# A chunked RWKV-7 recurrence on Trainium2: the triangular inverses from two diagonal blocks of 16 and a corner product, in place of 31 steps over 32 rows

## The chip, the cores and the metric

The kernel runs on one core of one Trainium2 chip, as one program. The metric is the device time of one execution in microseconds (us). Of the kernel before three runs are given, and one execution was taken with the hardware profiler.

## What is computed

The program is a long chain of layers over 256 tokens of width 1024: an attention and gated-MLP layer, expert layers, feed-forward layers, a second attention, and near the end one RWKV-7 time mixing. Only the time mixing is touched. Its core, cut from the reference:

```python
def rwkv7_step(state, inp):
    r_t, w_t, k_t, v_t, a_t, b_t = inp
    sa = jnp.einsum('bhvk,bhk->bhv', state, a_t)
    state = (state * w_t[:, :, None, :] + sa[..., None] * b_t[:, :, None, :]
             + v_t[..., None] * k_t[:, :, None, :])
    return state, jnp.einsum('bhvk,bhk->bhv', state, r_t)

def rwkv7_time_mix(h, mix, ...):
    ...
    seqs = (tm(r_h), tm(w_h), tm(k_h), tm(v_h), tm(-kk), tm(kk * a_h))
    _, y = lax.scan(rwkv7_step, jnp.zeros((B, H, N, N), f32), seqs)
    ...
```

There are 16 heads of 64, and everything is fp32. Written as here, this is 256 dependent steps. The kernel does it in chunks of 32 tokens: within a chunk, what the steps do to each other is a strictly lower triangular 32 x 32 matrix for each head, and the inverse of one minus that matrix takes the place of the 32 steps.

## The kernel before, in words

`wkv` computes the recurrence. The constants: `C` = 32 tokens in a chunk, `CH` = 4 chunks in a tile of 128 tokens, `NT` = 2 tiles, `RH` = 16 heads, `NS` = 32 pairs of tile and head. A chunk sits on 32 of the 128 partitions, so one instruction of VectorE handles four chunks; the 32 pairs lie along the free axis.

Each engine has its own list of instructions, in the order of the code; semaphores tie the lists together. There is no planner. Around the change they do this:

- TensorE transposes the scaled keys (`flip`, L3304), makes the products of keys with keys (`grams`, L3312), sums decays (L3335, L3340), makes the products within a chunk (L3349, two tiles, results in `bank0` to `bank7`), then keys by values (L3358, two tiles), then `w2` (L3366) and `w1` (L3375), which read the inverses `inv`, then `write` (L3387) and the first read of the state (L3423). From there eight steps, one for each chunk, follow each other.
- VectorE masks the grams (L3558: `GA` for the solve, `GK` for L3349), transposes `GA` (L3620), and then inverts. `XT` starts as the identity and holds the transposed inverses of all 128 systems. Step i of 31 multiplies the finished columns with row i of the system (L3625) and adds the products to the later columns (L3627); each is an instruction over (i+1) x (31-i) elements for every partition, and each waits for the one before. After steps 4 and 10 come the masks of `GK`, after step 14 the K products (L3634). A last transpose (L3636) gives `inv` and the signal `solved`. Behind it stand the A products (L3638), L3652 and L3655, and only then the evacuation of a bank of `w2` (L3642).
- ScalarE copies the banks of L3349 (L3511) and those of L3358 (L3515), then its share of the evacuations (L3519).
- SyncE moves parts of L3511's results between partitions (L3249), loads rows of weights (L3252 to L3256), and at the end of the recurrence issues the weights of the next part (L3261); GpSimd clears `XT` before the solve.

TensorE waits before `w2` like this:

```python
            pe.wait_ge(kv_out.sem, CT)
            pe.wait_ge(solved.sem, 1)
            w2(0, 6)
            w1(0, range(CH), 0)
```

`kv_out` counts the eight copies L3515, `solved` the last transpose of VectorE. `C`, `CH`, `RH` and `NS` belong to `wkv`; the code runs once in the program.

## Time and profile before

| what | value |
|---|---|
| median of three runs | 2705.49 us |
| the three runs | 2704.85, 2705.49, 2709.05 us |
| span of the profiled execution | 2706.4 us |
| TensorE matmuls busy | 2380.3 us (88%) |
| TensorE weight loads busy | 1586.5 us (59%) |
| VectorE busy | 1862.4 us (69%) |
| ScalarE busy | 1218.7 us (45%) |
| mean granted TensorE clock | 0.963 |

The profiled execution's span, first to last instruction, is the only time given of it; it lies 0.9 us above the median. Busy shares are means over the whole program. The part around the change is the stretch from about 2370 to 2470 us, less than 4% of the span, and must be read by itself. Times in the rows are from the span's start. A matmul of the code in fp32 stands as two records in the profile.

### The profile page before, as it was taken

How to read it: one execution, taken by the hardware profiler on the slowest of the kernel's cores; microseconds unless marked ns; L12 is line 12 of the kernel's file. 1: busy time of each engine (PE TensorE's matmuls, PEld its weight loads, DVE VectorE, ACT ScalarE, POOL GpSimd, SP SyncE). 2: the span in 40 equal slices, each digit the busy share in tenths (PEclk: the TensorE clock that was granted, in tenths of full speed). 3: DMA queues.
4: the chain of work that ended last, by engine and by line, in shares of the span. 5: the costliest groups of instructions: out<-in, count | busy, mean ns of one | idle time of the engine just before them, and what ended most of it. 6: DMA issues, size and time to landing. Idle time of an engine off the chain costs nothing. (4 is left out here: it accounts for less than half of the span.)

```text
span 2706.4 us, 35151 instructions
## 1 busy us (share of the span) xinstructions
PE 2380.3 (88%) x12882; PEld 1586.5 (59%) x12882; DVE 1862.4 (69%) x3462; ACT 1218.7 (45%) x2588; POOL 622.8 (23%) x529
## 2 busy tenths in 40 slices
PE   6988788888888988888778799999999998977999
PEld 4774334333334444343333268898888887866887
DVE  4767866677667867867765666676667666797665
ACT  3433434444444544444434454457445444534543
POOL 0003444554444434455544400000000000000000
PEclk9988999999999999999999999999999998977999
DMA  9789999999999999999999945542555554212553
GB/s 386 257 329 423 403 427 427 424 427 424 424 411 418 376 426 411 427 427 427 427 424 426 427 160 186 186 156 98 183 186 181 188 188 165 91 50 111 179 187 116
DMA packets 121706, 811.27 MB, mean 300 GB/s; under 512 B 15713, under 2 KB 18825, under 8 KB 26584
## 3 DMA queue, kind: packets, MB, share of 16 engines
q0 software_dynamic: 74160, 540.05, 47.7%
q1 hardware_dynamic: 47400, 269.32, 27.5%
q8 instruction: 85, 1.39, 0.2%
q14 instruction: 61, 0.50, 0.0%
HBM read 807.12 MB, written 1.15 MB: 299 GB/s over the span
## 5 line engine op out<-in xcount | busy, mean ns | idle before, releaser
L1402 PE MATMUL bank<-rows,diag 128*128 128x512 f32 (+1 forms) x2060 | 995.9, 620 | 212.6 <-ACT diag L1559 212.1
L1797 DVE CUSTOM_DVE_ANT_0 rows<-rows,h 128x1024 f32<-128x1024 f32 (+1 forms) x512 | 620.3, 1224 | 359.7 <-DMA rows<-in_peer_rows,idx 353.3
L1402 PEld LDWEIGHTS bank<-rows,diag 128*128 128x128 f32 (+1 forms) x2060 | 371.8, 194 | 739.7 <-ACT diag L1559 421.1
L1281 POOL DMA_INDIRECT rows<-in_peer_rows,idx x512 | 609.0, 1189 | 741.5 <-PE bank L1402 679.3
L1550 ACT ACTIVATE picks<-picks 128x1 f32<-128x1 f32 (+1 forms) x512 | 103.3, 202 | 637.9 <-DVE picks L1797 617.5
L2142 PE MATMUL bank<-hT_pair,halves 128*128 128x512 f32 x864 | 307.2, 399 | 0.4 <-DVE hT_pair L2020 0.4
L2143 PE MATMUL bank<-hT_pair,halves 128*128 128x256 f32 x864 | 242.2, 280 | 0.0
L1559 ACT ACTIVATE diag<-const_table,picks 128x128 f32<-128x128 f32 (+1 forms) x512 | 205.5, 401 | 48.0 <-ACT picks L1554 1.1
L2076 DVE TENSOR_TENSOR halves<-weight_ring,halves 128x2048 fp32r<-128x2048 f32 x74 | 169.3, 2289 | 74.3 <-ACT halves L2071 74.1
L2142 PEld LDWEIGHTS bank<-hT_pair,halves 128*128 128x128 f32 x864 | 162.3, 188 | 40.9 <-DVE hT_pair L2020 0.9
L1314 PE MATMUL bank<-halves_b,halves_a 128*128 128x256 f32 x912 | 172.0, 331 | 0.0
L2071 ACT CAST halves<-weight_ring 128x2048 fp32r<-128x2048 f32 x74 | 141.3, 1911 | 50.3 <-PE bank L2151 27.0
L2143 PEld LDWEIGHTS bank<-hT_pair,halves 128*128 128x128 f32 x864 | 163.1, 189 | 0.8
L1554 ACT ACTIVATE picks<-picks 128x1 f32<-128x1 f32 (+1 forms) x512 | 150.8, 294 | 18.9 <-ACT picks L1550 0.4
L1314 PEld LDWEIGHTS bank<-halves_b,halves_a 128*128 128x128 f32 x912 | 125.0, 191 | 55.7 <-issue 55.7
L2076 DVE TENSOR_TENSOR halves_b<-weight_ring,halves_b 128x2048 fp32r<-128x2048 f32 x36 | 82.5, 2292 | 63.7 <-ACT halves_b L2071 63.7
L2142 PE MATMUL bank<-hT_pair,halves_b 128*128 128x512 f32 x336 | 119.4, 398 | 1.5 <-DVE work L2252 1.5
L3746 POOL MEMSET weight_ring<- 128x1024 f32 x1 | 1.0, 952 | 499.7 <-POOLq L2985 499.7
L2151 PE MATMUL bank<-halves_a,hidden 128*128 128x512 f32 x320 | 103.7, 395 | 0.0
L2076 DVE TENSOR_TENSOR halves_a<-weight_ring,halves_a 128x2048 fp32r<-128x2048 f32 x36 | 82.4, 2289 | 25.1 <-ACT halves_a L2071 25.1
L2071 ACT CAST halves_a<-weight_ring 128x2048 fp32r<-128x2048 f32 x36 | 69.0, 1916 | 59.4 <-PE bank L2151 57.4
L2143 PE MATMUL bank<-hT_pair,halves_b 128*128 128x256 f32 x336 | 94.2, 280 | 0.0
(571 smaller groups left out, 3772.2 us busy)
## 6 DMA issues: line engine op xcount, KB each, us to landing
weight_ring<-in_ffn_w_gate SPq DMA_DIRECT2D x44, 1024.0 KB, 4.7
weight_ring<-in_ffn_w_up SPq DMA_DIRECT2D x44, 1024.0 KB, 4.8
weight_ring<-in_ffn_w_down SPq DMA_DIRECT2D x44, 1024.0 KB, 4.8
mod_ring<-in_mod_w SPq DMA_DIRECT2D x16, 1024.0 KB, 7.5
weight_ring<-in_peer_w_q SPq DMA_DIRECT2D x16, 1024.0 KB, 11.3
half_ring<-in_mod_w SPq DMA_DIRECT2D x24, 512.0 KB, 7.2
rows<-in_mod_w SPq DMA_DIRECT2D x12, 1024.0 KB, 8.1
weight_ring<-in_attn_w_in SPq DMA_DIRECT2D x12, 1024.0 KB, 4.7
```

Of the source, the lines that this page charges most:

```text
L1281: nc.gpsimd.indirect_dma_start(ring[:, s], None, dram["peer_rows"], bass.IndirectOffsetOnAxis(ap=idx[:, T, n:n + 1], axis=0)).then_inc(row ...
L1314: mm = nc.tensor.matmul(kit.bank[hh % 2][:, half * SEQ:(half + 1) * SEQ], w[:, k, half * P:(half + 1) * P], t[:, :, k, :], start=(k == 0 a ...
L1402: mm = nc.tensor.matmul(bank[:, :], diag[0:n, j % DIAG_SLOTS], ring[0:n, j % ROW_SLOTS, D + half * 512:D + (half + 1) * 512], start=(j in ...
L1550: gelued.up(nc.scalar.activation(its_dot, its_dot, ACT.Gelu_apprx_tanh))
L1554: scaled.up(nc.scalar.activation(its_weight, its_dot, ACT.Copy, scale=its_gate))
L1559: weighed.up(nc.scalar.activation(diag[r, j % DIAG_SLOTS], eye[r], ACT.Copy, scale=its_weight))
L1797: dotted.up(nc.vector.tensor_tensor_reduce(out=ring[r, s, 0:D], in0=ring[r, s, 0:D], in1=its_h, scale=1.0, scalar=0.0, op0=ALU.mult, op1=A ...
L2071: self.kit.nc.scalar.copy(hi, w).then_inc(self.high_made.sem, 1)
L2076: self.kit.nc.vector.tensor_tensor(lo, w, hi.bitcast(F32), ALU.subtract).then_inc(self.split.sem, 1)
L2142: nc.tensor.matmul(bank[:, :], w_hi[:, k, cols], halves.pair[:, k, :], start=(k == 0), stop=False, skip_group_check=True)
L2143: mm = nc.tensor.matmul(bank[:, SEQ:2 * SEQ], w_lo[:, k, cols], halves.hi[:, k, :], start=False, stop=(k == KD - 1), skip_group_check=True)
L2151: mm = self.kit.nc.tensor.matmul(self.kit.bank[4 + 2 * T + half][:, :], hidden[:, f % 2, s, T * P:(T + 1) * P], w[:, s, half * 512:(half + ...
```

## The change

The 32 x 32 systems are cut in four 16 x 16 quarters. VectorE inverts the two diagonal ones side by side: 15 steps in place of 31, each over 2 x (i+1) x (15-i) elements. Three transposes of half the size follow; the first two are written to `own_blocks` and signalled first, the third goes to `inv`. The K products move behind them. The lower-left quarter of the inverse is the product of the first block's inverse, the system's own quarter and the second block's inverse. TensorE makes it: 128 small products into `bank6`, four products with the identity that put the diagonal block into `bank7`, and 128 more (`finish_corner`) that add the corner there. ScalarE copies the first result to `corner_t` and the last one to `inv`. The waits for `grams_a` and `grams_k` become one counter, with the same points.

```diff
--- before.py
+++ after.py
@@ -3172,8 +3172,12 @@
     xw, xa = (a[:].rearrange("p t (a n) -> p (t a) n", n=SEQ) for a in (A, L))
     scratch = by_tile(slot(4))
     KV = W.ring[:, SLOTS // 2 + 1:SLOTS // 2 + 3, :].rearrange("p s (c n) -> p (s c) n", c=4)
-    XT, terms = (slot(4)[:, i * C * C:(i + 1) * C * C].rearrange("p (j t) -> p j t", j=C) for i in range(2))
+    HC = C // 2
+    XT = slot(4)[:, 0:C * C].rearrange("p (j t) -> p j t", j=C)
+    terms = slot(4)[:, C * C:C * C + C * HC].rearrange("p (b j t) -> p b j t", b=2, t=HC)
     sy = slot(5)[:, 0:C * C].rearrange("p (j t) -> p j t", j=C)
+    on_diagonal = lambda i: slot(i)[:, 0:C * C + C].rearrange("p (b n) -> p b n", b=2)[:, :, 0:HC * C].rearrange("p b (j t) -> p b j t", t=C)[:, :, :, 0:HC]
+    own_blocks = slot(5)[:, 0:C * C].rearrange("p (u t) -> p u t", t=C)
     inv = slot(5)[:, C * C:2 * C * C].rearrange("p (u t) -> p u t", t=C)
     GV = by_tile(kit.hT[:].rearrange("p a n -> p (a n)"))
     KT0, BT0 = (kit.hT[:].rearrange("p a n -> p (a n)")[:, i * D:(i + 1) * D].rearrange("p (a n) -> p a n", n=P) for i in range(2))
@@ -3187,8 +3191,9 @@
     summed, exped = kit.count("decays_summed"), kit.count("decays_exped")
     r_scaled, a_scaled, kk_scaled, k_scaled = (kit.count(n) for n in ("r_scaled", "a_scaled", "kk_scaled", "k_scaled"))
     turned, placed, placed_dve = kit.count("wkv_turned"), kit.count("wkv_placed"), kit.count("wkv_placed_dve")
-    grams_a, grams_k, masked_a, masked_k = (kit.count(n) for n in ("grams_a", "grams_k", "masked_a", "masked_k"))
-    cleared, solved = kit.count("inverse_cleared"), kit.count("solved")
+    grams_made, masked_a, masked_k = (kit.count(n) for n in ("grams_made", "masked_a", "masked_k"))
+    cleared, solved = kit.count("inverse_cleared"), kit.count("diagonal_solved")
+    corner = kit.count("corner_product")
     parted = kit.count("state_decayed")
     k_state, a_state, bonus_read = (kit.count(n) for n in ("k_state", "a_state", "bonus_products"))
     within, within_out, kv, kv_out = (kit.count(n) for n in ("within_made", "within_copied", "kv_made", "kv_copied"))
@@ -3199,6 +3204,7 @@
     with kit.sb("arT", [P, NT, 2 * KD, 5, C]) as arT, \
             kit.sb("gram_a", [P, NS, 2 * C]) as GA, kit.sb("state", [P, KD, HD]) as S, \
             kit.sb("state_part", [P, KD, HD]) as part, nc.Block() as block:
+        corner_t = GA[:, :, 0:HC]
         GK = wide_in[:].rearrange("p t n -> p (t n)").rearrange("p (u j) -> p u j", j=2 * C)
         BT, KT = (BT0, turned1[:, 0]), (KT0, turned1[:, 1])
         Y = wide_in
@@ -3304,7 +3310,7 @@
                         mm = nc.tensor.transpose(kit.bank[4 + half][:, i * P:(i + 1) * P], src[:, T, k * P:(k + 1) * P], kit.ident)
                     turned.up(mm)
 
-            def grams(T, keys, j, bank, columns_of, done):
+            def grams(T, keys, j, bank, columns_of):
                 for half in range(2):
                     wait_placed(pe, j, half)
                 for hh in range(RH):
@@ -3312,20 +3318,20 @@
                         mm = nc.tensor.matmul(kit.bank[bank + hh % 2][chunk(c), hh // 2 * 2 * C:(hh // 2 + 1) * 2 * C],
                                               keys[T][side(hh), hh // 2, chunk(c)], columns_of(T, hh, c), start=True, stop=True)
                     if hh // 2 == KD - 1:
-                        done.up(mm)
+                        grams_made.up(mm)
 
             for j in range(4):
                 flip(j)
-            grams(0, BT, 2, 0, first_a, grams_a)
+            grams(0, BT, 2, 0, first_a)
             flip(4)
             flip(5)
             pe.wait_ge(innered.sem, 4)
-            grams(1, BT, 5, 2, first_a, grams_a)
+            grams(1, BT, 5, 2, first_a)
             flip(6)
-            grams(0, KT, 6, 6, block_of, grams_k)
+            grams(0, KT, 6, 6, block_of)
             flip(7)
             pe.wait_ge(masked_a.sem, 2)
-            grams(1, KT, 7, 0, block_of, grams_k)
+            grams(1, KT, 7, 0, block_of)
 
             pe.wait_ge(masked_a.sem, 4)
             for q in range(4):
@@ -3339,10 +3345,33 @@
                     n = (k * NT + T) * CH
                     mm = nc.tensor.matmul(kit.bank[2][:, n:n + CH], L[:, T, k * P:(k + 1) * P], kit.ends, start=True, stop=True)
             summed.up(mm)
+
+            pe.wait_ge(masked_k.sem, 2)
+            pe.wait_ge(solved.sem, 1)
+            for u in range(NS):
+                for c in range(CH):
+                    mm = nc.tensor.matmul(kit.bank[6][chunk(c), u * HC:(u + 1) * HC], GA[chunk(c), u, 0:C], own_blocks[chunk(c), u, 0:HC],
+                                          start=True, stop=True, tile_position=(c * C, c * C))
+            corner.up(mm)
+            for c in range(CH):
+                nc.tensor.matmul(kit.bank[7][chunk(c), :], kit.ident[chunk(c), chunk(c)], own_blocks[chunk(c), :, HC:],
+                                 start=True, stop=True, tile_position=(c * C, c * C))
             pe.wait_ge(exped.sem, 15)
+
+            def finish_corner():
+                pe.wait_ge(placed.sem, len(on_act) + 1)
+                for u in range(NS):
+                    for c in range(CH):
+                        mm = nc.tensor.matmul(kit.bank[7][c * C:c * C + HC, u * HC:(u + 1) * HC], corner_t[chunk(c), u, :],
+                                              own_blocks[chunk(c), u, HC:], start=False, stop=True, tile_position=(c * C, c * C),
+                                              skip_group_check=True)
+                corner.up(mm)
 
             for T in range(NT):
                 pe.wait_ge(masked_k.sem, 2 * T + 2)
+                if T:
+                    finish_corner()
+                    pe.wait_ge(placed.sem, len(on_act) + 2)
                 for half in range(2):
                     for hh in range(8 * half, 8 * half + 8):
                         for c in range(CH):
@@ -3400,7 +3429,7 @@
                 shared.up(mm)
 
             pe.wait_ge(kv_out.sem, CT)
-            pe.wait_ge(solved.sem, 1)
+            pe.wait_ge(solved.sem, 2)
             w2(0, 6)
             w1(0, range(CH), 0)
             pe.wait_ge(a_state.sem, NT)
@@ -3504,7 +3533,12 @@
                 exps(rest, T, 2 + 2 * T, -1.0, 5 + 2 * T)
             act.wait_ge(summed.sem, 9)
             exped.up(nc.scalar.activation(PC[:].rearrange("p k t c -> p (k t c)"), kit.bank[2][:, 0:KD * CT], ACT.Exp, scale=-rate))
+            act.wait_ge(corner.sem, 1)
+            placed.up(nc.scalar.copy(corner_t, kit.bank[6][:, :].rearrange("p (u t) -> p u t", t=HC)))
             for T in range(NT):
+                if T:
+                    act.wait_ge(corner.sem, 2)
+                    placed.up(nc.scalar.copy(inv[:, :, HC:], kit.bank[7][:, :].rearrange("p (u t) -> p u t", t=HC)))
                 for half in range(2):
                     act.wait_ge(within.sem, 2 * T + half + 1)
                     for i, dst in enumerate((XE, XO)):
@@ -3552,9 +3586,9 @@
         def _(dve):
             step, add, mul = kit.dve, ALU.add, ALU.mult
             tt, stt = nc.vector.tensor_tensor, nc.vector.scalar_tensor_tensor
-            def mask(G, at, grams, masked, T, b):
+            def mask(G, at, first, masked, T, b):
                 for i in range(2):
-                    dve.wait_ge(grams.sem, 2 * T + i + 1)
+                    dve.wait_ge(grams_made.sem, first + 2 * T + i + 1)
                     masked.up(tt(G[:, T * RH + i:(T + 1) * RH:2, :], kit.bank[b + i][:, :].rearrange("p (a t) -> p a t", t=2 * C),
                                  chunks[:, at:at + 2 * C].unsqueeze(1).to_broadcast([P, KD, 2 * C]), mul))
 
@@ -3609,31 +3643,33 @@
             key(0)
             place_half(3)
             k_scaled.up(tt(Kd[:, 0], K[:, 0], down[:, 0], mul))
-            mask(GA, P + 2 * C, grams_a, masked_a, 0, 0)
+            mask(GA, P + 2 * C, 0, masked_a, 0, 0)
             key(1)
             place_half(4)
             place_half(5)
             k_scaled.up(tt(Kd[:, 1], K[:, 1], down[:, 1], mul))
-            mask(GA, P + 2 * C, grams_a, masked_a, 1, 2)
+            mask(GA, P + 2 * C, 0, masked_a, 1, 2)
 
             dve.wait_ge(masked_a.sem, 2 * NT)
             step(nc.vector.transpose(sy.rearrange("p j t -> p t j"), GA[:, :, 0:C].rearrange("p u t -> p t u")))
             dve.wait_ge(cleared.sem, 2)
-            for i in range(C - 1):
-
-                n, later = C - 1 - i, XT[:, 0:i + 1, i + 1:]
-                step(tt(terms[:, 0:i + 1, 0:n], XT[:, 0:i + 1, i].unsqueeze(2).to_broadcast([P, i + 1, n]),
-                        sy[:, i, i + 1:].unsqueeze(1).to_broadcast([P, i + 1, n]), mul))
-                ins = tt(later, later, terms[:, 0:i + 1, 0:n], add)
-                step(ins)
+            x_blocks, s_blocks = on_diagonal(4), on_diagonal(5)
+            for i in range(HC - 1):
+                n, later = HC - 1 - i, x_blocks[:, :, 0:i + 1, i + 1:]
+                final = x_blocks[:, :, 0:i + 1, i].unsqueeze(3).to_broadcast([P, 2, i + 1, n])
+                shares = s_blocks[:, :, i, i + 1:].unsqueeze(2).to_broadcast([P, 2, i + 1, n])
+                step(tt(terms[:, :, 0:i + 1, 0:n], final, shares, mul))
+                step(tt(later, later, terms[:, :, 0:i + 1, 0:n], add))
                 if i in (4, 10):
-                    mask(GK, P, grams_k, masked_k, i // 10, 0 if i == 10 else 6)
-                if i == 14:
-                    for T in range(NT):
-                        dve.wait_ge(exped.sem, 12 + 2 * T)
-                        k_state.up(tt(K[:, T], K[:, T], rest[:, T], mul))
-
-            solved.up(nc.vector.transpose(inv.rearrange("p u t -> p t u"), XT.rearrange("p j t -> p t j")))
+                    mask(GK, P, 2 * NT, masked_k, i // 10, 0 if i == 10 else 6)
+
+            nc.vector.transpose(own_blocks[:, :, 0:HC].rearrange("p u t -> p t u"), XT[:, 0:HC, :])
+            solved.up(nc.vector.transpose(own_blocks[:, :, HC:].rearrange("p u t -> p t u"), XT[:, :, HC:].rearrange("p j t -> p t j")))
+            solved.up(nc.vector.transpose(inv[:, :, 0:HC].rearrange("p u t -> p t u"), XT[:, :, 0:HC].rearrange("p j t -> p t j")))
+            for T in range(NT):
+                dve.wait_ge(exped.sem, 12 + 2 * T)
+                k_state.up(tt(K[:, T], K[:, T], rest[:, T], mul))
+            dve.wait_ge(solved.sem, 2)
             for T in range(NT):
                 a_state.up(tt(A[:, T], A[:, T], rest[:, T], mul))
             dve.wait_ge(a_state.sem, NT)
```

TensorE, from the sums of decays to the first product of `w2`. Here `bank` is one of the eight result banks, and `weight_ring` also holds the inverses. Before:

```order
L3340 MATMUL bank<-const_table,L 128x4 [waits decays_exped]
L3340 MATMUL bank<-const_table,L 128x4 x15
L3349 MATMUL bank<-V,KK 64x64 [waits masked_k,decays_exped]
L3349 MATMUL bank<-V,KK 64x64 x63
L3349 MATMUL bank<-V,KK 64x64 [waits masked_k]
L3349 MATMUL bank<-V,KK 64x64 x63
L3358 MATMUL bank<-V,K 64x64 [waits within_copied,k_state]
L3358 MATMUL bank<-V,K 64x64 x63
L3358 MATMUL bank<-V,K 64x64 [waits within_copied,k_state]
L3358 MATMUL bank<-V,K 64x64 x63
L3366 MATMUL bank<-weight_ring 32x64 [waits solved,kv_copied]
```

After, from the first row behind the same L3346 (L3340 before):

```order
L3353 MATMUL bank<-weight_ring,gram_a 32x16 [waits diagonal_solved,masked_k]
L3353 MATMUL bank<-weight_ring,gram_a 32x16 x127
L3357 MATMUL bank<-weight_ring,const_table 32x512 x4
L3378 MATMUL bank<-V,KK 64x64 [waits masked_k,decays_exped]
L3378 MATMUL bank<-V,KK 64x64 x63
L3365 MATMUL bank<-weight_ring,gram_a 16x16 [waits wkv_placed,masked_k]
L3365 MATMUL bank<-weight_ring,gram_a 16x16 x127
L3378 MATMUL bank<-V,KK 64x64 [waits wkv_placed]
L3378 MATMUL bank<-V,KK 64x64 x63
L3387 MATMUL bank<-V,K 64x64 [waits within_copied,k_state]
L3387 MATMUL bank<-V,K 64x64 x63
L3387 MATMUL bank<-V,K 64x64 [waits within_copied,k_state]
```

Two groups of 128 calls and one of four now stand ahead of parts that had no wait for VectorE's solve, one of them between the two tiles of the products within a chunk.

VectorE, at the end of the solve. L3625/L3627 of before are L3661/L3662 after, L3636 is replaced by L3666 to L3668, and L3671 are the K products. Before:

```order
L3625 TENSOR_TENSOR weight_ring<-weight_ring 128x31 [waits dve_step]
L3627 TENSOR_TENSOR weight_ring<-weight_ring 128x31 [waits dve_step]
L3636 STREAM_TRANSPOSE weight_ring<-weight_ring 128x32x32 [waits dve_step]
L3638 TENSOR_TENSOR A<-A,weight_ring 128x1024 x2
L3652 TENSOR_TENSOR weight_ring<-R,key_decayed 128x1024 [waits a_state]
L3652 TENSOR_TENSOR weight_ring<-R,key_decayed 128x1024
L3655 TENSOR_TENSOR weight_ring<-weight_ring,key_rows 128x1024 [waits bonus_products]
```

After:

```order
L3661 TENSOR_TENSOR weight_ring<-weight_ring 128x2x15 [waits dve_step]
L3662 TENSOR_TENSOR weight_ring<-weight_ring 128x2x15 [waits dve_step]
L3666 STREAM_TRANSPOSE weight_ring<-weight_ring 128x16x32 [waits dve_step]
L3667 STREAM_TRANSPOSE weight_ring<-weight_ring 128x16x32
L3668 STREAM_TRANSPOSE weight_ring<-weight_ring 128x16x32
L3671 TENSOR_TENSOR K<-K,weight_ring 128x1024 [waits decays_exped] x2
L3674 TENSOR_TENSOR A<-A,weight_ring 128x1024 [waits diagonal_solved]
L3674 TENSOR_TENSOR A<-A,weight_ring 128x1024
L3688 TENSOR_TENSOR weight_ring<-R,key_decayed 128x1024 [waits a_state]
```

The steps end at half the width, the K products stand behind the transposes, and the A products wait for both signals of the solve.

## Rows read from the trace of the kernel before

**Rows 1.** The head of the page.

```profile
span 2706.4 us, 35151 instructions
```

**Rows 2.** Timeline, VectorE: start us, length us, engine, line, what, count [idle before].

```profile
2388.69 0.19 DVE L3625 TENSOR_TENSOR weight_ring<-weight_ring 128x31 f32<-128x31 f32 x1
...
2389.14 0.22 DVE L3625 TENSOR_TENSOR weight_ring<-weight_ring 128x60 f32<-128x60 f32 x1
...
2389.66 0.25 DVE L3625 TENSOR_TENSOR weight_ring<-weight_ring 128x87 f32<-128x87 f32 x1
...
2390.84 0.30 DVE L3625 TENSOR_TENSOR weight_ring<-weight_ring 128x135 f32<-128x135 f32 x1
...
2391.51 1.29 DVE L3558 TENSOR_TENSOR KK<-bank,chunk_table 128x512 f32<-128x512 f32 x2
...
2416.76 2.07 DVE L3636 STREAM_TRANSPOSE weight_ring<-weight_ring 128x1024 f32<-128x1024 f32 x1
2418.74 2.31 DVE L3638 TENSOR_TENSOR A<-A,weight_ring 128x1024 f32<-128x1024 f32 x2
2421.08 2.36 DVE L3652 TENSOR_TENSOR weight_ring<-R,key_decayed 128x1024 f32<-128x1024 f32 x2
...
2425.87 0.69 DVE L3642 COPY weight_ring<-bank 128x512 f32<-128x512 f32 x1
```

**Rows 3.** Timeline, TensorE's matmul records up to w2's first.

```profile
2394.27 3.70 PE L3335 MATMUL bank<-L,chunk_table 128*128 128x512 f32 x8
2397.81 3.63 PE L3340 MATMUL bank<-const_table,L 128*128 128x4 f32 x32
2401.75 5.61 PE L3349 MATMUL bank<-V,KK 32*64 32x64 f32 x250 [0.31 <-ACT chunk_decay L3506]
...
2407.26 1.24 PE L3358 MATMUL bank<-V,K 32*64 32x64 f32 x91
2411.47 1.80 PE L3358 MATMUL bank<-V,K 32*64 32x64 f32 x127 [2.97 <-issue]
2415.32 0.80 PE L3358 MATMUL bank<-V,K 32*64 32x64 f32 x34 [2.05 <-issue]
2418.97 0.28 PE L3366 MATMUL bank<-weight_ring 32*32 32x64 f32 x1 [2.86 <-DVE weight_ring L3636]
```

**Rows 4.** Timeline, ScalarE: the last four copies of L3358's banks.

```profile
2416.16 2.05 ACT L3515 COPY weight_ring<-bank 128x512 f32<-128x512 f32 x4 [2.02 <-PE bank L3358]
```

**Rows 5.** TensorE's waits, 2370 to 2430: waiting line, releaser, total us, times, longest.

```profile
PE bank L3358 <- issue: 5.0, 2, 3.0
...
PE bank L3375 <- issue: 1.0, 1, 1.0
...
PE bank L3366 <- issue: 0.8, 1, 0.8
```

**Rows 6.** Windows: stretch, length, busy time (records) by engine, granted clock, DMA share, GB/s.

```profile
2401.70:2411.40 9.70, 6.74 (x351) 6.52 (x351) 9.12 (x20) 4.30 (x9) 0.94 (x1) 0.82 0.31 70
2411.40:2415.25 3.85, 1.80 (x127) 1.61 (x128) 3.47 (x12) 2.05 (x4) 0.00 (x0) 0.68 0.86 233
2415.25:2422.50 7.25, 3.57 (x128) 3.17 (x127) 7.01 (x11) 2.64 (x5) 0.00 (x0) 0.50 0.21 82
2422.50:2426.30 3.80, 2.79 (x128) 2.49 (x128) 3.73 (x4) 0.00 (x0) 0.00 (x0) 0.50 0.50 133
2418.95:2428.95 10.00, 8.00 (x288) 7.32 (x289) 9.86 (x12) 1.28 (x4) 0.00 (x0) 0.50 0.42 110
```

**Rows 7.** DMA queues, 2411.40 to 2415.25, then 2370 to 2470: packets, MB, share.

```profile
q8 instruction: 1, 0.02, 1.8%
...
q8 instruction: 19, 0.31, 1.3%
```

**Rows 8.** Timeline, TensorE: the last records ahead of the first read of the state.

```profile
2426.93 1.82 PE L3387 MATMUL bank<-weight_ring,A 32*64 32x64 f32 x30
2428.95 1.97 PE L3423 MATMUL bank<-state,arT 64*64 64x64 f32 x32 [0.20 <-DVE state L3647]
```

## Prediction

> **What bounds the kernel now.** The page gives the profiled execution: span 2706.4 us [rows 1], against a median of 2705.5 over the three runs shown (2704.9 to 2709.1). The sum below is a difference made on that execution's rows and is added to the median; the two differ by 0.9 us. The change touches only the stretch from about 2386 to 2430 us, so I read the rows there: first VectorE's timeline, because the change is written for it, then TensorE's and ScalarE's in the same stretch, then TensorE's waits and its counts by window, to see whether these engines have room.
>
> VectorE is busy without a gap [rows 2]: first step at 2388.69, last transpose 2416.76 to 2418.83. TensorE's first product with the inverse starts at 2418.97 [rows 3], 0.14 us later. So far the solve looks like the bound, and nearly all of its 30 us look removable.
>
> TensorE and ScalarE tell more. TensorE ends the products L3358 at 2415.32 + 0.80 = 2416.12 [rows 3]; ScalarE then copies four of their banks, 2416.16 to 2418.21 [rows 4], and the same TensorE wait asks for those copies as well (kv_out). The other chain is therefore ready at 2418.2 + 0.14 = 2418.35. **However short the solve gets, w2 can start at most 0.6 us earlier unless TensorE's own chain gets shorter, and the change makes it longer.**
>
> Why does that chain take 14.4 us (2401.75 to 2416.12) for 512 matmul records? (Each fp32 matmul of the code is two records: L3358 has 128 calls and 256 records.) The rows show 351 records, then nothing for 2.97 us; 127, then nothing for 2.05 us; then 34 [rows 3]. Both stops stand in the middle of a loop with no wait in it, and the waits view books them as "issue" [rows 5]. Counted from stop to stop, the windows hold 127, 128 and 128 records [rows 6]; the last of them lies in w2 and w1, where the same "issue" stops of 0.8 and 1.0 us stand [rows 5]. The queue "instruction" moved one 16 KB block in the window of 127 records and 19 of them in 100 us [rows 7]. I read this as **code loading: every 128 matmuls with their weight loads need a new block, and a block comes every 3.8 us.** The restarts are 2411.47 and 2415.32, 3.85 apart with transfers running [rows 3]; in w2 and w1 the window from stop's end to stop's end is 3.80 long, at half clock [rows 6]. TensorE executes 128 such matmuls in 1.8 us at full clock [rows 3] and in 2.8 at half clock [rows 6], both under 3.8. It can take one block ahead: the first 351 records ran unbroken since blocks had come during the large, slow L3335 and L3340 (7.3 us for 40 records).
>
> [...]
>
> **The change, part by part.**
>
> VectorE's steps. 62 instructions (31 each on L3625 and L3627, of 31 to 256 elements) become 30 of 30 to 128 elements. From the rows 31 elements take 0.19, 60 take 0.22, 87 take 0.25 and 135 take 0.30, with 0.04 between [rows 2]. The new sizes 30, 56, 78, 96, 110, 120, 126, 128 and back again give 2 x 3.8 = 7.6 us, with gaps 8.8. Before, 2388.69 to 2416.76 less 4.7 for the two mask pairs and the K products was 23.4. Removed: 14.6 us of VectorE time.
>
> The order behind it. 2388.69 + 8.8 + the two mask pairs (1.2 each; their grams are ready, since TensorE was at L3335 by 2394.27 [rows 3]) = 2399.9. Two half transposes, not in the trace: I take half of the 2.07 us of the whole one, as they move half the elements; the upper bound is 2.07 each. First signal at 2402.0. The third transpose, the two K products moved behind it (2.3 us, as the A products L3638), the A products themselves (2.3), L3652 and L3655 (2.4 each) end near 2412.5; before, evacuation L3642 came only at 2425.87 [rows 2]. All of that is VectorE time off the path, if TensorE is late.
>
> TensorE, first corner product. It waits on the first signal. Its chain was free at 2397.81 + 3.63 = 2401.44 (L3340), so the start is 2402.1, 0.35 later than L3349 started before. Queued behind this wait are all of L3349, L3358, w2 and w1. It adds 128 calls = 256 records. The four identity products (8 records, 512 columns; four row groups) and finish_corner (128 calls = 256 records) come before the second half of L3349. Added: **520 records; in all 1032 stand ahead of w2 where 512 stood.**
>
> Their price. Bounds: at the best pace in the trace, 14 ns (127 in 1.80 us [rows 3]), 520 cost 7.3 us; at the pace of whole blocks, 3.8 us per 128 = 30 ns, 15.4 us. I take the second, as every stretch of over 351 such records kept that pace. Block by block: the start lies 95 records before a block's end as before; that end passes at 2402.1 + 1.3 to 2.1 = about 2403.8; seven more blocks (95 + 7 x 128 = 991 records) at 3.8 end at 2430.4; the last 41 take 0.6 to 0.9 (14 to 22 ns): 2431.1. Copies of the four banks and the signal, 2.05 + 0.14 + 0.04: **w2 starts at 2433.3, 14.4 later than 2418.97.**
>
> ScalarE's two copies. The copy of the product runs while TensorE does the identity products and half of L3349: nothing. The second is waited for before the second half of L3349 (bank 7): 0.59 plus two signals, 0.9 us of idle TensorE. I cost it at nothing since the next block is on its way meanwhile; without that cover it costs 0.9. ScalarE's L3511 copies of the first tile stand ahead of it in its order and are done by then.
>
> SyncE. The transfers of L3249 for tile 1 wait for the later copies L3511 and now meet those of L3252 and L3254/L3256 in a row, some 2425 to 2436. Before, the traffic of the first lay in the window from 2411.40 (DMA share 0.86) and that of the last in the one from 2422.50 (0.50) [rows 6]; their readers come in the second tile's steps, 15 us or more behind w2, and shift with it: nothing. GpSimd's one memset waits on the same copies and is off the path.
>
> From w2 on. 288 records lie between w2's start and the first read: 10.0 us [rows 6], block-bound and now unaltered. VectorE waits there instead of being late: L3642 could come 0.5 earlier, but the 30 records of L3387 end at 2428.75 and the read started at 2428.95 [rows 8], so 0.2 us of gain. The steps shift one for one, and so do the weights of the next part: SyncE issues them (W.issue at L3261) only behind the last steps.
>
> Sum: +14.4 - 0.2 = **+14.2 us: 2719.7.**
>
> **Rivals.**
>
> One, code loading is hidden, so the time is not slower. 1032 records at 14 ns are 14.4 us, plus 0.9 for bank 7 and 2.2 for the copies: w2 at 2419.6; w2 and w1 in 3.6 and L3387 in 1.8 give a read at 2425.2, 3.8 earlier than now: 2701.7. At the 22 ns of L3349 (5.61 us for 256) it is 6.6 later: 2712.1. It decides at 21 ns, where the sum passes the line of +5.4. [...] Against it: four "issue" stops, all 128 apart. Middle value 2706.
>
> Two, the time follows VectorE's chain alone: L3642 would come 13.4 us earlier, 2692.1. It needs a TensorE chain that is through by 2412; the one of before, with half the records, ended at 2416.1. Nearly excluded.
>
> Three, VectorE's new instructions cost more than their element counts say (three free dimensions; half transposes at full price, 2 x 1.03 more; 0.06 more on each of 30, 1.8): the first corner product starts up to 3.9 later: 2719.7 to 2723.6. Nothing speaks for it; the rows have two dimensions at most.
>
> Four, blocks come more slowly under the transfers that now run together: five blocks at 4.3 us instead of 3.8, 2722.2. For it: the longest period seen, 3.85, is the one with the DMA share at 0.86 [rows 6].
>
> **How the numbers follow.** Forecast with blocks 0.2 us either way of 3.8 (seven of them: 1.4) and 1 us for the clock of the steps (the windows show 0.50 to 0.82 [rows 6]): 2717 to 2722, chance 0.68. Rival three 0.08, rival four 0.08, rival one 0.12 (0.1 of it within the line), rival two 0.02, else 0.02. A measurement of this kernel can tell about 0.2%, 5.4 us, from no change. Faster 0.03, same 0.11, slower 0.86. The range takes in three and four and leaves out most of one and two: 2713 to 2725.
>
> **What would show it.** In the profile after: VectorE's solve ends near 2400 and VectorE then waits (right), TensorE shows about eight "issue" stops, one per 128 records, from 2402 to 2431, and w2 starts near 2433. Wrong, if the corner products run at under 20 ns each without such stops (rival one), if the first of them starts after 2403.5 (three), or if the stops lie 4.3 us apart (four). The forecast also falls if w2 starts as said and the later steps take the time back.

## The result and the profile after

| | before | changed |
|---|---|---|
| median | 2707.7 us (5 runs) | 2721.7 us (5 runs) |
| lowest to highest | 2704.9 to 2714.4 | 2719.3 to 2726.9 |
| span of the profiled execution | 2706.4 us | 2723.6 us |
| ratio | | 1.005, 95% interval 1.0037 to 1.0063 |

The changed kernel is slower by 0.5%, 10 to 17 us. The profiled execution reached the solve 2.5 us later than the one of before (first step at 2391.24 against 2388.69 [rows 2]), ahead of anything that was changed. So I compare stretches inside the recurrence, not clock times.

The head of the page after, and its line on the code queue:

```profile
span 2723.6 us, 36164 instructions
...
PE 2392.5 (88%) x13402; PEld 1595.8 (59%) x13402; DVE 1849.5 (68%) x3432; ACT 1219.7 (45%) x2590; POOL 633.4 (23%) x529
...
q8 instruction: 89, 1.46, 0.2%
```

VectorE has 13 us less work than before (1862.4), TensorE 12 us and 520 matmul records more. The code queue (q8) moved 89 blocks; in the page of before its line reads `q8 instruction: 85, 1.39, 0.2%`. Four blocks for 520 records is one for each 130; in the 100 us around the change before (2370 to 2470) it was 19 blocks [rows 7] for 2338 records, one for each 123. Timeline of VectorE after (start us, length us):

```profile
2391.24 0.19 DVE L3661 TENSOR_TENSOR weight_ring<-weight_ring 128x30 f32<-128x30 f32 x1
...
2396.42 0.29 DVE L3661 TENSOR_TENSOR weight_ring<-weight_ring 128x128 f32<-128x128 f32 x1
...
2402.06 0.21 DVE L3662 TENSOR_TENSOR weight_ring<-weight_ring 128x30 f32<-128x30 f32 x1
2402.31 1.05 DVE L3666 STREAM_TRANSPOSE weight_ring<-weight_ring 128x512 f32<-128x512 f32 x1
2403.22 1.03 DVE L3667 STREAM_TRANSPOSE weight_ring<-weight_ring 128x512 f32<-128x512 f32 x1
...
2412.13 2.36 DVE L3691 TENSOR_TENSOR weight_ring<-weight_ring,key_rows 128x1024 f32<-128x1024 f32 x2
2440.67 0.69 DVE L3678 COPY weight_ring<-bank 128x512 f32<-128x512 f32 x1 [26.18 <-PE bank L3395]
```

The solve is as short as meant: 13.0 us from its first step to the first signal, where before 30.1 us lay between the first step and `solved` [rows 2]. VectorE then waits 26.18 us for TensorE. Timeline of TensorE's matmul records after, from the first corner product to w2:

```profile
2404.39 3.17 PE L3353 MATMUL bank<-weight_ring,gram_a 32*32 32x16 f32 x223 [1.40 <-DVE weight_ring L3667]
2408.84 0.63 PE L3353 MATMUL bank<-weight_ring,gram_a 32*32 32x16 f32 x33 [1.27 <-issue]
2409.29 1.91 PE L3357 MATMUL bank<-weight_ring,const_table 32*32 32x512 f32 x8
2411.13 2.91 PE L3378 MATMUL bank<-V,KK 32*64 32x64 f32 x128
2413.97 0.87 PE L3365 MATMUL bank<-weight_ring,gram_a 32*16 32x16 f32 x86
2416.19 1.55 PE L3365 MATMUL bank<-weight_ring,gram_a 32*16 32x16 f32 x128 [1.35 <-issue]
2420.49 0.53 PE L3365 MATMUL bank<-weight_ring,gram_a 32*16 32x16 f32 x42 [2.75 <-issue]
2421.72 3.57 PE L3378 MATMUL bank<-V,KK 32*64 32x64 f32 x122 [0.70 <-ACT weight_ring L3541]
...
2427.44 1.70 PE L3387 MATMUL bank<-V,K 32*64 32x64 f32 x127 [0.65 <-issue]
2431.23 1.03 PE L3387 MATMUL bank<-V,K 32*64 32x64 f32 x43 [2.10 <-issue]
2434.40 0.31 PE L3395 MATMUL bank<-weight_ring 32*32 32x64 f32 x1 [2.14 <-ACT weight_ring L3549]
```

These rows answer to [rows 3]. Count from stop to stop: 223, then 33 + 8 + 128 + 86 = 255, then 128, then 256, then 127. Every "issue" stop stands at a multiple of 128 records from the one before (a record is missing now and then). In windows of 0.1 us q8's blocks fall at 2406.5, 2413.8, 2417.8, 2425.1 and 2429.0, each before or at the start of one of the five stops, and the stop ends 2.2 to 2.7 us behind it. From 2408.84 to 2431.23 six blocks passed in 22.39 us, 3.73 each. The single blocks differ, as the windows of this stretch show (columns as in [rows 6]):

```profile
2408.80:2416.15 7.35, 6.00 (x255) 4.16 (x255) 5.62 (x5) 2.64 (x5) 0.00 (x0) 0.72 0.02 4
2416.15:2420.45 4.30, 1.55 (x128) 1.32 (x128) 0.00 (x0) 0.00 (x0) 0.00 (x0) 0.53 0.55 126
2420.45:2427.40 6.95, 5.60 (x256) 5.34 (x255) 0.00 (x0) 2.73 (x5) 0.79 (x1) 0.56 0.02 5
2427.40:2431.20 3.80, 1.70 (x127) 1.58 (x128) 0.00 (x0) 2.05 (x4) 0.15 (x1) 0.85 0.66 157
```

The two windows of two blocks each had the DMA engines idle (share 0.02): 3.68 and 3.48 us a block. The two with transfers beside them took 4.30 and 3.80. At w2 TensorE waits for ScalarE's copies, no longer for VectorE's transpose as in [rows 3].

TensorE's waits after, 2386 to 2452 (those of before are [rows 5]):

```profile
PE bank L3365 <- issue: 4.1, 2, 2.8
PE bank L3387 <- issue: 2.7, 2, 2.1
PE bank L3395 <- ACT weight_ring L3549: 2.1, 1, 2.1
PE bank L3395 <- issue: 2.1, 1, 2.1
PE bank L3353 <- DVE weight_ring L3667: 1.4, 1, 1.4
PE bank L3353 <- issue: 1.3, 1, 1.3
```

Two spans say where the time went. From the first record behind L3340 (L3346 after) to w2's first: 17.2 us before (2401.75 to 2418.97 [rows 3]), 30.0 after (2404.39 to 2434.40). From w2's first to the first read of the state: 10.0 before [rows 3, 8], 11.0 after. The stretch from VectorE's first step to that read is 40.3 before and 54.2 after, 13.9 more; what follows the read differs by under 1 us.

### The profile page after: what moved, and what is told of

Same layout as the page of the kernel before. It is cut to its first block and busy times, and to the rows that moved or that the text cites. A ratio compares the mean times of both kernels' runs of the same rounds, so it can differ in the third digit from the quotient of the medians.

```text
span 2723.6 us, 36164 instructions
## 1 busy us (share of the span) xinstructions
PE 2392.5 (88%) x13402; PEld 1595.8 (59%) x13402; DVE 1849.5 (68%) x3432; ACT 1219.7 (45%) x2590; POOL 633.4 (23%) x529
## 5 line engine op out<-in xcount | busy, mean ns | idle before, releaser
L1281 POOL DMA_INDIRECT rows<-in_peer_rows,idx x512 | 619.6, 1210 | 731.5 <-PE bank L1402 670.3
```

The source lines that it names most:

```text
L1281: nc.gpsimd.indirect_dma_start(ring[:, s], None, dram["peer_rows"], bass.IndirectOffsetOnAxis(ap=idx[:, T, n:n + 1], axis=0)).then_inc(row ...
```

## The experiments

For each run I give three spans of its profile. **Chain**: TensorE's first record behind the decay sums to w2's first. **W2**: w2's first record to the first read. **Stretch**: VectorE's first step to that read; it has a spread of its own of 1 to 3 us: the first step's place against TensorE's chain varies (13.1 us ahead of L3349 before, 11.6 in the first run below), and the changed kernel itself gave 54.2 and 57.1. Each run has one profile. Ratios are to the kernel before on the same chip.

| run | records ahead of w2 | chain | W2 | stretch | ratio (95%) |
|---|---|---|---|---|---|
| before | 512 | 17.2 | 10.0 | 40.3 | |
| changed | 1032 | 30.0 | 11.0 | 54.2 | 1.005 (1.0037 to 1.0063) |
| short solve alone | 512 | 16.7 | 10.6 | 38.9 | 1.000 (0.999 to 1.0011) |
| products alone | 1032 | 31.7 | 11.7 | 56.1 | 1.0044 (1.0031 to 1.0057) |
| products alone, looped | 968 (code of 648) | 26.2 | 9.5 | 49.5 | 1.0027 (1.0016 to 1.0037) |
| 64 columns | 1032 | 32.9 | 10.2 | 56.9 | 1.0032 (1.0016 to 1.0048) |
| half the products | 776 | 23.7 | 10.2 | 47.7 | 1.0033 (1.0021 to 1.0045) |
| 4 columns | 1032 | 32.2 | 12.4 | 58.3 | 1.0062 (1.0044 to 1.008) |
| changed, again | 1032 | 32.4 | 11.5 | 57.1 | 1.0069 (1.005 to 1.0088) |
| changed, early loads | 1032 | 32.4 | 7.3 | 53.5 | 1.0045 (1.0029 to 1.0061) |
| the same, again | 1032 | 32.2 | 7.1 | 52.5 | 1.0042 (1.0029 to 1.0055) |
| before, early loads | 512 | 16.6 | 9.5 | 40.2 | 1.000 (0.999 to 1.0009) |

My theory: TensorE's code sets w2's start, one block for each 128 matmul records with their weight loads, every 3.7 to 3.8 us. The rivals: the products cost their running time; VectorE's chain sets the time.

### The short solve alone

```diff
-            for u in range(NS):
-                for c in range(CH):
-                    mm = nc.tensor.matmul(kit.bank[6][chunk(c), u * HC:(u + 1) * HC], GA[chunk(c), u, 0:C], own_blocks[chunk(c), u, 0:HC],
...
-                    finish_corner()
-                    pe.wait_ge(placed.sem, len(on_act) + 2)
```

> The changed kernel with VectorE's short solve alone: the corner products, the identity products, finish_corner and ScalarE's two copies of them are left out, so the corner of each inverse is not computed. Measure: from VectorE's first step of the solve to TensorE's first read of the state, 40.3 us before (2388.69 to 2428.95), 54.2 with the change (2391.24 to 2445.39). Theory (TensorE's chain, bound by its code, sets w2's start; it was ready 0.6 us behind the old solve's end): w2 starts at most 0.6 earlier, stretch 39.3 to 40.3, the whole within 2 us of the kernel before. Rival (the solve on VectorE was the bound): 13.4 us less, stretch 26.9, time 13 us below before.

The time did not move (ratio 1.000). The stretch came out at 38.9, a little under the 39.3 expected; of the 1.4 us, 1.45 is the earlier place of TensorE's chain against the first step. The chain itself is 16.7 against 17.2: 0.5 us. (The copies were done 0.6 us ahead of the old solve's end, 2418.21 against 2418.83, not behind it as the expectation has it.) But the last run of the table, with the old solve in place, has a chain of 16.6 as well, so this half microsecond is not told apart from the spread. VectorE's evacuation waits in this run's timeline:

```profile
2424.99 0.69 DVE L3651 COPY weight_ring<-bank 128x512 f32<-128x512 f32 x1 [11.15 <-PE bank L3373]
```

and TensorE's waits show what it had to wait for ahead of w2 (L3373), ScalarE's copies L3522:

```profile
PE bank L3365 <- issue: 4.8, 2, 2.7
PE bank L3373 <- ACT weight_ring L3522: 2.2, 1, 2.2
```

Without any price for the corner, halving the solve is worth half a microsecond at most. That VectorE's chain alone was the bound is out: the rival asked for 13 us, and the interval of the ratio allows 3 at most.

### The products alone

Into the kernel before, at the same two places:

```diff
+            def extra(bank, rows, width, **kw):
+                for u in range(NS):
+                    for c in range(CH):
+                        mm = nc.tensor.matmul(kit.bank[bank][c * C:c * C + rows, u * HC:(u + 1) * HC], GA[chunk(c), u, 0:width],
+                                              spare[chunk(c), u * HC:(u + 1) * HC], start=True, stop=True, tile_position=(c * C, c * C), **kw)
+                corner.up(mm)
...
+                    extra(7, HC, HC, skip_group_check=True)
```

> The kernel before, its solve of 31 steps untouched, with 520 matmul records of the same shapes added at the same two places and ScalarE's two copies between them; they read GA and the transposed system and their results go unused. Theory (one code block per 128 records, 3.7 to 3.8 us each): 520 records are 4.06 blocks, stretch 40.3 + 12.9 to 15 = 52.5 to 55, with issue stops 128 records apart, time 12 to 15 us above before. Rival (the products cost what they take to run, 7 to 14 ns a record, part of it hidden): 0 to 7 us above. Rival (VectorE's chain sets the time): 0.

0.44% above before, 8 to 15 us: about the whole loss (10 to 17), with VectorE's old solve in place. The stretch is 56.1, 1.1 over the range expected. TensorE's timeline in this run:

```profile
2401.81 2.57 PE L3348 MATMUL bank<-weight_ring,gram_a 32*32 32x16 f32 x224
2406.34 0.62 PE L3348 MATMUL bank<-weight_ring,gram_a 32*32 32x16 f32 x32 [1.95 <-issue]
...
2413.95 1.57 PE L3348 MATMUL bank<-weight_ring,gram_a 32*16 32x16 f32 x128 [1.96 <-issue]
2418.26 0.52 PE L3348 MATMUL bank<-weight_ring,gram_a 32*16 32x16 f32 x41 [2.73 <-issue]
```

128 records run in 1.57 us, and their successors start 4.31 us after them.

### The products from a loop

Of the edit against the kernel before, this is what differs from the products alone:

```diff
+                def four(us):
+                    for u in us:
+                        for c in range(CH):
...
+                with pe.Fori(0, 6) as i:
+                    four(range(4))
+                corner.up(four(range(4, 8)))
```

> As the kernel before with the added products, but each group of 128 calls is a loop of 7 passes over 16 calls at fixed addresses and 16 more behind it: 520 records run as before, from the code of 136. Theory (code): the added code is 1.1 blocks, 4 us, and the running time of 1032 records (14 to 22 ns) and 14 branches takes over: stretch 44 to 49, at least 4 us less than with straight code. Rival (the running time or the number of executed records sets the cost): no less than the straight version. Open: what a branch costs when its target lies across a block's edge; if it waits for code every pass, the stretch is far longer.

This is the run that tells code from running time, but it is not quite the run that was meant. `Fori(0, 6)` makes six passes and not seven: TensorE executed 224 records for each group where 256 were meant, 968 ahead of w2 in place of 1032. The page shows it (13402 records in the page of the products alone):

```profile
PE 2391.3 (88%) x13338; PEld 1595.1 (59%) x13338; DVE 1863.2 (69%) x3462; ACT 1219.6 (45%) x2590; POOL 632.1 (23%) x529
...
q8 instruction: 86, 1.41, 0.2%
```

Both groups come from a quarter of the code; the code queue moved 86 blocks, three fewer than with straight code. The chain is 26.2 against 31.7, 5.5 us less, and the medians of these two, run side by side, are 2716.8 against 2723.7. The 64 records that were not executed are an eighth of the added ones: 1.0 us at the 16 ns at which this run executed them, 1.9 us even at the 30 ns of straight code. So some 3.6 us or more of the 5.5 are code, an estimate from single profiles; the medians, 6.9 us apart, go the same way. The loop also writes the same 64 columns of the bank and reads the same operands in every pass; whether that has a part was not tried. The first group now runs without a stop:

```profile
2402.17 3.60 PE L3349 MATMUL bank<-weight_ring,gram_a 32*32 32x16 f32 x224
2405.60 1.91 PE L3359 MATMUL bank<-weight_ring,const_table 32*32 32x512 f32 x8
2407.43 2.94 PE L3372 MATMUL bank<-V,KK 32*64 32x64 f32 x128
```

In the second group three stops of 0.40, 0.15 and 0.15 us are left, inside the loop. The stretch of 49.5 is 0.5 over the range expected. The chain is still 9.0 over that of before. The added code of 136 records is 1.1 blocks, 4 us by the period of 3.7 to 3.8. I take the other 5 to be running time that had been hidden beside code; no run shows the two apart.

### Wider and narrower products

In both groups 64 columns in place of 16; these are parts of the first group's lines:

```diff
-GA[chunk(c), u, 0:C], own_blocks[chunk(c), u, 0:HC],
+GA[chunk(c), u, 0:C], own_blocks[chunk(c), min(u, 30):min(u, 30) + 2, :],
```

> The changed kernel with the 256 corner calls over 64 columns in place of 16 (results wrong there); same number of instructions. Theory (code is the bound, 128 records of 64 columns run in 1.8 to 2.8 us, under 3.8): stretch 54.2 within 1 us, time as with the change. Rival (they cost their running time): at half clock 64-column records took 22 ns and these 14, so 512 x 8 to 13 ns = 4 to 7 us more.

The time is not above the changed kernel's (ratios 1.0032 and 1.005, intervals overlapping). But the stretch is 56.9, outside the 54.2 within 1. One profile could not tell columns from spread, so the opposite edit was run too, `own_blocks[chunk(c), u, 0:4]`, beside an unaltered copy.

> The changed kernel with the corner calls over 4 columns in place of 16 (12 of 16 columns of each product are left out); same instructions. Over 64 columns the stretch came out at 56.9, 2.7 above the changed kernel's 54.2. Theory (code alone): 54.2 within 1. Rival (a block's fetch begins only when part of the block before it has run, so the records' own time counts in part): 0.5 to 1.5 less, 52.7 to 53.7. Rival (running time in full): 512 records save 3 us or more.

> The changed kernel once more, unaltered, for the spread of its own stretches beside the others of this call: 54.2 within 1 us if the stretch is a steady measure; if it comes out at 56 or more, the 2.7 us of the wide products were spread and not their columns.

The copy came out at 57.1 and the 4 columns at 58.3: the 2.7 us were spread. With 4, 16, 16 and 64 columns the chain is 32.2, 30.0, 32.4 and 32.9 us. Four times the columns or a quarter of them leave it within the spread of one and the same kernel. My "within 1" was too narrow, for a reason that the copy's rows show:

```profile
2407.91 0.62 PE L3353 MATMUL bank<-weight_ring,gram_a 32*32 32x16 f32 x33 [1.27 <-issue]
...
2415.75 1.56 PE L3365 MATMUL bank<-weight_ring,gram_a 32*16 32x16 f32 x128 [1.93 <-issue]
...
2432.69 1.03 PE L3387 MATMUL bank<-V,K 32*64 32x64 f32 x43 [2.50 <-issue]
```

Again 768 records, six blocks, between the first and the last: 24.78 us, 4.13 each instead of 3.73. Part of that lies in single blocks with transfers beside them (4.62 us from 2428.07 to 2432.69, DMA share 0.75), part in blocks with almost none (8.02 us for two from 2420.05, share 0.08); what makes the latter slower than 3.5 is open. The granted clock does not explain it: in the run with 64 columns a block took 3.85 us at a granted clock of 1.00 and a DMA share of 0.01 (2406.96 to 2410.81), while the changed kernel took 3.48 a block at 0.56.

### Half the products

```diff
-            for u in range(NS):
+            for u in range(0, NS, 2):
```

> The changed kernel with the products made for every second pair only (the others' corners are not computed): 264 added records in place of 520. Theory (3.73 us per 128 records): 256 records less are 7.5 us less, stretch 54.2 to about 46.7 (45.5 to 48), time about 7.5 below the changed kernel. Rival (running time, 7 to 14 ns a record): 1.8 to 3.6 less, stretch 50.6 to 52.4.

Stretch 47.7, time 5.6 below the changed kernel's first median and 10.6 below that of the copy run beside it; the code queue moved 87 blocks. The chain grows from 17.2 to 23.7 to 30.0 or 32.4 for 0, 264 and 520 added records: 25 ns for each of the first 264, 25 to 34 for the others. The group of 128 records itself ran in 1.70 us here, 13 ns a record, so its running time alone would have cost half of that. Blocks of code against added records, from the pages: 85, 86, 87 and 89 for 0, 136, 264 and 520 records of added code.

### Transfers beside the code

```diff
+            sp.wait_ge(grams_made.sem, 4 * NT)
+            for i, name in enumerate(("rw_lnx_g_2", "rw_lnx_b_2")):
+                late_in.up(sp.dma_start(ln[:, i], bcast(dram[name], D)), 16)
             for T in range(NT):
+                if T:
+                    sp.wait_ge(bonus_read.sem, NT)
+                    late_in.up(sp.dma_start(g2, dram["rw_g2_2"][0, 0:P]), 16)
...
```

> The changed kernel with SyncE's two row loads issued right behind the grams and the five gate loads ahead of the second tile's transfers, so that they no longer run beside w2's first code block. Theory (transfers in the queues delay a block by 1 us or so; the 2.1 us stop inside w2 is that): w2's start to the read 11.0 becomes about 10 (9.3 to 10.3), stretch 53.2. Rival (transfers don't matter to the blocks): 54.2 unchanged. The whole moves by 1 us at most, not measurable in the time.

Seven loads move: the two rows (`rw_lnx_g_2`, `rw_lnx_b_2`) to a place behind the grams, the five of the gate (`rw_g2_2`) ahead of the second tile's transfers. W2 fell from 11.0 (11.5 in the copy) to 7.3 us, more than the 9.3 expected. Windows over that span, first of the unaltered copy, then of this run (length, busy and records of TensorE, its weight loads, VectorE, ScalarE, GpSimd, granted clock, DMA share, GB/s):

```profile
2435.80:2447.40 11.60, 8.04 (x289) 7.38 (x290) 2.99 (x5) 1.41 (x5) 0.00 (x0) 0.50 0.25 61
```

```profile
2434.10:2441.40 7.30, 6.83 (x289) 6.41 (x289) 3.05 (x6) 1.29 (x4) 0.00 (x0) 0.62 0.02 4
```

The same 289 records: 8.04 busy and 3.6 stopped with the DMA engines 25% busy, 6.83 busy and 0.5 stopped with them idle. So 3.1 us of the gain are stops and 1.2 are shorter busy time, at a granted clock of 0.62 in place of 0.50. With the loads moved, TensorE's waits show no issue stop inside W2, where the copy had one of 2.67 us. Part of the gain is paid back earlier, where the gate loads now run beside a block of the chain, in this run's window:

```profile
2418.18:2423.30 5.12, 3.15 (x128) 2.85 (x128) 0.00 (x0) 1.66 (x3) 0.00 (x0) 0.50 0.90 218
```

That block is the longest seen, at a DMA share of 0.90; the next one took 3.45 at 0.02. The chain is 32.4, at the upper end of the changed kernel's 30.0 and 32.4. The steps behind the read were 3.5 us shorter too (42.1 against 45.6), at a granted clock of 0.84 in place of 0.68 to 0.72; whether the loads have a part in that was not tried apart.

> The changed kernel with early loads once more, beside the kernel before on the same chip: in the first call it lay 0.45% above before where the unaltered changed kernel lay 0.69% above. Theory (the transfers cost the code blocks 1 to 3 us, the rest was the clock of the steps, 0.84 then): stretch 53 to 55, w2 to the read 7 to 9, steps 42 to 46, time 10 to 13 us above before. Rival (it was all spread): w2 to the read 10 to 12.

W2 7.1, chain 32.2, stretch 52.5, steps 42.7, and again a block of 5.12 us beside the gate loads; the ratio is 1.0042, where the unaltered kernel had 1.005 and 1.0069. The gain of 4 us inside W2 is shown twice by the spans. In the total the intervals of the ratios overlap: the medians are 11.0 and 12.8 us above before, where the unaltered kernel was 14.0 and 19.1 above.

Would it help the kernel before? Here only the two row loads were moved, not the five of the gate.

> The kernel before with SyncE's two row loads issued behind the grams, where TensorE runs few and large matmuls. In the profile of before the code block wanted inside w2 came late, beside those loads. Theory (traffic delays a block): the 0.8 us stop inside w2 goes; but VectorE's chain up to the read is 10.4 us long behind the solve and hides it, so the stretch is 39.5 to 40.3 and the time within 2 us of before. Rival (code stops in w2 and w1 set the read): stretch 37.5 to 38.5. If the steps behind gain as they did in the changed kernel with early loads (3.5 us), the time is 3 to 5 us below before.

No: ratio 1.000, stretch 40.2. The stop of 0.8 us inside w2 became 0.37 and did not go; the one inside w1, beside the gate loads (DMA share 0.49), grew from 1.0 to 1.65. VectorE was busy for 9.37 of the 9.51 us of W2 and released the read, so the stops ahead of it cost little. I found no version that is faster than the kernel before.

## Why the prediction was right, and where it was not

Forecast 2719.7 us in a range of 2713 to 2725; measured 2721.7. The sum was +14.2; measured were +14.0 between the medians and +13.9 in the stretch. An agreement this close is luck: the same kernel run again lay 19.1 us above its kernel before, with a stretch 16.8 longer, and two misses of opposite sign cancel, as shown below. The mechanism, one block of code for each 128 records with the chain ahead of w2 as the bound, is what the runs show. By its steps:

- **At most 0.6 us to gain from a shorter solve.** Right as a bound: 0.5 in the chain with the solve alone, no more than the spread, and no change in time.
- **VectorE's steps, 8.8 us.** Measured 2391.24 to 2402.31 less two mask pairs of 1.2: 8.7. The half transposes took 1.05 and 1.03, each 0.91 after the other: half of the whole's 2.07 [rows 2], as taken. The first signal came 13.0 us after the first step; forecast 13.3. With three free dimensions 128 elements took 0.29 us, where 135 with two had taken 0.30 [rows 2]: they cost nothing here (rival three).
- **One block per 128 records.** Right, and every stop of the changed kernel is on that grid. That the stops wait for code I read from q8's blocks, 2.2 to 2.7 us ahead of each stop's end, and from the looped run; that a block comes ahead, from the trace of before: q8's blocks fall there at 2393.9 and 2397.6, beside L3335 and L3340, and the next at 2404.0, 2.25 us into the 351 unbroken records. The period of 3.8 was 3.73 in this profile and 4.13 in another of the same kernel. Rival four, slower blocks under transfers, was right in part: blocks took 3.45 to 4.0 us with the DMA engines idle (share 0.08 or less), and 3.85 to 5.12 at shares of 0.86 to 0.91; in the profile of the changed kernel one of the six stood at 4.3, not five. The 1.80 us for 127 records that the prediction calls full clock ran at a granted clock of 0.87 (2411.47 to 2413.27); nothing in the sum hangs on it.
- **w2 starts 14.4 us later** (14.3 by its own terms, 2433.3 less 2418.97). It was 12.9 in the profile (first step to w2: 30.3 and 43.2 us). Of the 1.5 us too much, 1.05 lie in the first stop: TensorE went on 4.45 us after the first record (2408.84), where the sum had 1.7 + 3.8 = 5.5; the other 0.4 are 0.07 for each of six blocks. The start was 0.3 earlier and the last records with their copies 0.3 longer than summed. These were terms mis-sized, not a wrong mechanism.
- **From w2 to the read unaltered but for a gain of 0.2.** This step failed: it took 1.0 us more. I had costed SyncE's transfers at nothing by looking only at who reads them. Moved later they ran beside w2's code block, and a stop of 2.1 us stood there in place of 0.8. With the loads at this place W2 was 10.2 to 12.4 us in the changed kernel and its variants, so the 1.0 us of one profile is no more than the spread, and that the late loads made it is argued; early, they leave 7.1 to 7.3 us where I had taken 10 as given. The two misses cancel: -1.5 and +1.2.
- **ScalarE's copy into `inv` at nothing.** A stop of 0.70 us is booked to it (L3541). The next issue stop behind it was 0.65 us, short beside the 1.35 to 2.75 of the two before it, so I take most of it as hidden; it was not measured apart.
- **The steps shift one for one.** 45.7 after against 44.9 before from the read to the recurrence's last matmul, and the same 232.5 us from there to the end.

Rival one, that loading code is hidden, fails ahead of w2: there straight code stopped at multiples of 128 records, 0.65 to 2.75 us each in the changed kernel, and the looped run, with an eighth fewer added records from a quarter of their code, had a chain 5.5 us shorter than straight code. From w2 on with early loads 289 records ran without an issue stop, behind a wait of 2.1 us for ScalarE.

## What to carry to other kernels

The small fp32 matmuls of this kernel cost their code before their columns: 128 records (64 calls) per 3.7 to 4.1 us on average, with 4, 16 or 64 columns. Count the matmuls ahead of the wait, not only the time of the engine that is relieved, and read what else the wait asks for: the second condition of w2's wait was ready only 0.6 us ahead of the one that ended it. When an edit moves a transfer, ask what the code queue is fetching at its new place: w2 to the read took 11.0 and 11.5 us with the row and gate loads beside it, 7.1 and 7.3 without.

## What was not expected of the hardware

- With the DMA engines idle (share 0.02), 288 records from w2 to the read ran in 7.1 to 7.3 us; with the row and gate loads beside them (share 0.36 and 0.25) they took 11.0 and 11.5 in the same kernel. Between 11.5 and 7.3, 1.2 us are shorter busy time, at a granted clock of 0.62 in place of 0.50.
- Blocks of code came every 3.45 to 4.0 us with the DMA engines idle (share 0.08 or less), and took 3.85 to 5.12 us at shares of 0.86 to 0.91. The average differs between executions of one kernel, 3.73 and 4.13 us, and moves its stretch by 3 us (54.2 and 57.1).
- TensorE ran a loop of six passes over 16 matmul calls, and 16 calls behind it, in 3.60 us: 224 records without a stop, 16 ns each. Straight code ran its first 224 records in 2.57 us and then stopped for 1.95.
